# Down-projection of 18 of 22 blocks by one level of Strassen's algorithm, one block pair at a time

**Profiler page.** The page is one execution under the profiler, slowest core; times in us unless marked ns, Lnnn a source line. Parts: engine busy times, 40 slices in busy tenths (PEclk is TensorE's granted clock), DMA queues, the critical chain, the costliest instruction groups (busy, mean ns, idle before and its releaser), DMA issues.

```text
span 1878.3 us, 25402 instructions
## 1 busy us (share of the span) xinstructions
PE 1820.8 (97%) x8928; PEld 1517.3 (81%) x8928; DVE 953.9 (51%) x1422; ACT 666.6 (35%) x1161; POOL 953.1 (51%) x518
## 2 busy tenths in 40 slices
PE   6999999999999999999999999899999999999998
PEld 6788888888887788878878878678888888888887
DVE  5355454100014766774355544777777877832212
ACT  7422223211013666621133322644444444432212
POOL 6833433445663677534432322677777777543320
PEclk9999999999999999999999999999999999999999
DMA  6511111344321888373222133233334343464312
GB/s 256 202 45 34 34 34 55 126 167 145 101 79 35 302 314 303 113 269 112 91 67 67 57 113 122 81 116 124 128 112 133 109 134 115 161 242 135 101 45 90
DMA packets 72668, 237.97 MB, mean 127 GB/s; under 512 B 6800, under 2 KB 17168, under 8 KB 69264
## 3 DMA queue, kind: packets, MB, share of 16 engines
q1 hardware_dynamic: 48720, 159.31, 25.9%
q10 hardware_dynamic: 23872, 77.60, 11.1%
HBM read 172.93 MB, written 63.96 MB: 126 GB/s over the span
## 4 chain that ended last, share of the span: by engine, by line
PE 65%; POOL 12%; issue 12%; DVE 5%; ACT 4%; DMA 1%; POOLq 0%; SPq 0%; ACTq 0%; DVEq 0%
PE ps L584 19%; PE ps L589 19%; PE ps L590 19%; POOL wl L514 8%; POOL zB L521 2%; PE ps L962 2%; ACT prow L1611 2%; PE ps L939 1%; DVE aneg L2322 1%; PE ps L1291 1%; PE ps L1293 1%; PE ps L1292 1%; DMA raw<-in_slabs 1%; PE ps L1090 0%; POOL wl L475 0%
## 5 line engine op out<-in xcount | busy, mean ns | idle before, releaser
L482 POOL TENSOR_SCALAR wh<-raw 128x1024 fp32r<-128x1024 f32 x76 | 211.8, 2787 | 512.8 <-PE ps L584 500.7
L584 PE MATMUL ps<-uh,wh 128*128 128x512 f32 (+1 forms) x576 | 228.3, 396 | 2.4 <-issue 2.4
L590 PE MATMUL ps<-uh,wl 128*128 128x512 f32 (+1 forms) x576 | 225.4, 391 | 0.0
L589 PE MATMUL ps<-ul,wh 128*128 128x512 f32 (+1 forms) x576 | 225.1, 391 | 0.0
L484 POOL TENSOR_TENSOR wl<-raw,wh 128x1024 fp32r<-128x1024 f32 x76 | 183.3, 2412 | 6.4
L514 POOL TENSOR_TENSOR wl<-raw,wh 128x512 fp32r<-128x512 f32 x88 | 140.4, 1616 | 34.3 <-ACT wh L1304 34.3
L501 POOL TENSOR_TENSOR over_rings<-over_rings 128x512 f32<-128x512 f32 x88 | 113.2, 1288 | 49.3 <-DMA over_rings<-in_slabs 44.0
L561 POOL TENSOR_TENSOR wl<-raw,wh 128x1024 fp32r<-128x1024 f32 x28 | 71.4, 2550 | 125.7 <-ACT wh L1304 125.7
L1997 DVE SCALAR_TENSOR_TENSOR ya<-zA,sm,ya 128x512 f32<-128x512 f32 x88 | 92.5, 1051 | 83.4 <-ACT ya L1850 76.3
L1997 DVE SCALAR_TENSOR_TENSOR yb<-zB,sm,yb 128x512 f32<-128x512 f32 x88 | 125.9, 1432 | 13.1 <-ACT yb L1850 6.9
L1304 ACT ACTIVATE wh<-raw 128x512 fp32r<-128x512 f32 (+1 forms) x124 | 90.5, 748 | 109.6 <-PE ps L584 78.2
(11 more groups left out here) (439 smaller groups left out, 4866.9 us busy)
## 6 DMA issues: line engine op xcount, KB each, us to landing
raw<-in_slabs SPq DMA_DIRECT2D x134, 512.0 KB, 3.6
over_rings<-in_slabs SPq DMA_DIRECT2D x22, 1024.0 KB, 7.1
s_s<-over_rings SPq DMA_DIRECT2D x22, 1024.0 KB, 4.9
ssm<-s_s SPq DMA_DIRECT2D x22, 512.0 KB, 3.7
raw<-s_s SPq DMA_DIRECT2D x22, 512.0 KB, 4.7
s_f<-yb ACTq DMA_DIRECT2D x22, 512.0 KB, 2.6
fs<-s_f ACTq DMA_DIRECT2D x22, 512.0 KB, 3.8
a<-in_slabs SPq DMA_DIRECT2D x22, 256.0 KB, 2.6
```

Of the source, the lines that this page charges most:

```text
L482: pool.tensor_scalar(wh[:, j, :], raw[:, j % RAWS, :], 1.0, None, ALU.mult).then_inc(S["w_hi"], 1)
L584: l = pe.matmul(o, lh, rh, start=start, stop=False)
L589: pe.matmul(o, lh, rl, start=False, stop=False)
L590: return pe.matmul(o, ll, rh, start=False, stop=stop)
```

**Old kernel.**

- median of three timed runs: 1877.7 us
- the profiled execution, its own time: 1880.26 us
- its span, first to last instruction: 1878.3 us
- PE busy in the span: 1820.8 us (97%)
- DVE, POOL, ACT busy: 953.9, 953.1, 666.6 us
- mean granted clock of TensorE: 0.991 of full speed

**Computes.**

```python
y = RMSNorm(h)                                      # h is 1024 x 1024
a, b = split(causal_dwconv3(y @ w_up) + b_conv)     # w_up is 1024 x 5632; a, b are 1024 x 2816
h = h + (silu(a) * b) @ w_down                      # w_down is 2816 x 1024
return RMSNorm(h) * g_final
```

**Change tried.** The first 18 hidden blocks are taken as nine pairs (block p with block p + 9). A pair's product is a 2 x 2 block product: weights A11 (block p, first 512 output channels), A21 (block p, last 512), A12 and A22 (the same of block p + 9); moving operand B11, B12 (block p, first and last 512 tokens) and B21, B22 (block p + 9). Strassen's algorithm in Winograd's form makes it of seven products.

- **TensorE.** The 864 matmuls of the first three groups become 63 steps (`NSTEP` = 7 products x 9 pairs) of 4 output blocks x 3 = 12 matmuls, 756 in all. All nine pairs of one product follow each other (`TURNS`) and add up in four banks; the products alternate between banks 0 to 3 and 4 to 7. The last group keeps its form; its rows are taken in another order (tokens 512 to 1023 first), and the first two rows in two passes.
- **Weight sums.** During retention SP loads both slab parts of a pair into `dsum` (two transfers of 512 KB in runs of 512 bytes), POOL makes the four sums of 128x512 (L579, the same four as for the up-projection), and SP stores them to DRAM as `s_d` (1 MB). There are nine pairs, one after each of the splits 2 to 10 of retention's slabs. The loops over retention's heads on DVE and ACT are written out.
- **Weights of a step.** SP loads half a slab (256 KB) for each step, 27 straight from the weights and 36 from `s_d`, into four half buffers of `raw`; ACT copies the high part (`step_hi`), POOL subtracts (`step_lo`), 128x512 each, into eight half slots.
- **Moving operand of a step.** ACT loads the four quarters of the nine pairs from `s_f` into on-chip memory in transfers of one to eight blocks. For every step ACT makes a high part (`move_hi`) and DVE a low part (`move_lo`) of 128x512, in four buffers `mvh_`, `mvl_`. DVE makes the four sums of the moving operand in place (`sum_t1` to `sum_t4`, each 9 times).
- **Collecting.** After each product DVE takes four banks into the residual `hD` or into `ud` (`onto`, 24 instructions for six of the products), ACT copies the first product to `ud`, and DVE adds `ud` to four quarters of the result (`add_u`, 16 instructions). Before, DVE took 48 halves into `hF`.

```diff
+NP = sum(FGROUPS[:-1]) // 2
+TURNS = (VA11, VA12, VS2, VS1, VS3, VS4, VA22)
+NSTEP = len(TURNS) * NP
...
 @@ POOL, retention
-            with pool.Fori(SLAB0["ret"] // SLOTS, SLAB0["mix"] // SLOTS) as i:
-                for j in range(SLOTS):
-                    split(i, j, SLAB0["ret"])
+            for s in range(SLAB0["ret"], SLAB0["ret"] + 3 * SLOTS):
+                split(s // SLOTS, s % SLOTS, SLAB0["ret"])
+                p = s - SLAB0["ret"] - 2
+                if 0 <= p < NP:
+                    t = dsum[p % 2]
+                    pool.wait_ge(S[f"ld_k{p % 2}"], 16 + 48 * (p // 2) + 32)
+                    four_sums(p, t[:, 0, half(0)], t[:, 1, half(0)], t[:, 0, half(1)], t[:, 1, half(1)])
...
 @@ SP, weights of a step
+                elif n > 3:
+                    sp.wait_ge(S["w_ready"], DN0 + n - 3)
...
 @@ PE
+            def step(n):
+                q, p = divmod(n, NP)
+                j, c = place_of(n)
+                pe.wait_ge(S["w_ready"], DN0 + n + 1)
+                pe.wait_ge(S["xT_lo"], X_LO + n + 1)
+                fh_, fl_ = mvh_[:, n % 4, :], mvl_[:, n % 4, :]
+                for m in range(CH):
+                    o = ps[:, 4 * (q % 2) + m, :]
...
+                    pe.matmul(o, wh[:, j, cm], fh_, start=p == 0 and q < 5, ...)
+                    pe.matmul(o, wh[:, j, cm], fl_, ...)
+                    l = pe.matmul(o, wl[:, j, cm], fh_, ...)
+                l.then_inc(S["w_used"], 1)
...
 @@ ACT
+            def move_hi(n):
+                q, p = divmod(n, NP)
+                if n < 4:
+                    act.wait_ge(S["p_done"], NV * (FB - 1) + VA11 + 1)
+                else:
+                    act.wait_ge(S["w_used"], DN0 + n - 3)
...
+                copy(mvh_[:, n % 4, :], moving(n)).then_inc(S["xT_hi"], 1)
...
+            for n in range(4, NSTEP):
+                move_hi(n)
+                if n + 1 < NSTEP:
+                    step_hi(n + 1)
...
 @@ DVE
+            for n in range(5, NSTEP):
+                move_lo(n)
+                if 0 <= n - 12 < NP:
+                    sum_t1(n - 12)
+                if 0 <= n - 15 < NP:
+                    sum_t2(n - 15)
+                    sum_t4(n - 15)
+                if 0 <= n - 24 < NP:
+                    sum_t3(n - 24)
+                if n == 2 * NP + 4:
+                    onto(c11, 1, ALU.add)
+                if n == 2 * NP + 6:
+                    add_u(c11)
+                if n == 3 * NP + 4:
+                    onto(lambda m: ud[:, m, :], 2, ALU.add)
+                if n == 3 * NP + 6:
+                    add_u(c22)
+                if n == 3 * NP + 7:
+                    add_u(c12)
+                if n == 3 * NP + 8:
+                    add_u(c21)
...
```

More of the change, by code:

```diff
@@ L120, in p_at @@
     k = SCALES.index(name)
[L121 to L126, removed]
+    return len(SCALES) * i + k + 1 + 2 * CH
+X_HI, X_LO = 2 * KB + 5 * CH, 2 * KB + 3 * CH
 FIRST = (VA11, VA12, VS2, VS1, VS3, VS4, VA22)
@@ L443, in _ @@
                 c0 += G
[L444 to L459, removed]
@@ new lines, in _ @@
+            for k in range(FGROUPS[-1]):
+                sp.wait_ge(S["w_ready"], DN0 + NSTEP - 1 + k)
+                at = UP_AT[-1] + 2 * FGROUPS[-1]
+                sp.dma_start(raw[:, k % RAWS, :].rearrange("p (m n) -> p m n", m=KB),
+                             slabs[at:at + KB, :, k * P:(k + 1) * P].rearrange("m p n -> p m n")).then_inc(
+                    S[f"ld{k % RAWS}"], 16)
+            for n in range(NT):
+                t = (n + CH) % NT
+                sp.wait_ge(S["o_y"], n + 1)
+                sp.dma_start(out[t * P:(t + 1) * P, :], orows[:, n % 2, :]).then_inc(S[f"out_st{n % 2}"], 16)
@@ L487, in _, with four_sums @@
                 split(s // SLOTS, s % SLOTS, 0, False)
[L488 to L496 removed]
+            def four_sums(n, a11, a12, a21, a22_):
                 for k, (o, p_, q_, op) in enumerate(((a22_, a21, a22_, ALU.add), (a21, a21, a11, ALU.subtract),
@@ new lines, in final_gain @@
+            def final_gain():
+                for b in range(2):
+                    pe.wait_ge(d_free[b], FF_USE0 + 2)
+                for k in range(KB):
+                    l = pe.transpose(ps[:, 4 + k // CH, k % CH * P:(k % CH + 1) * P],
+                                     smc("g_final", k).to_broadcast([P, P]), ident)
+                l.then_inc(S["rb_t"], 1)
+            for n in range(NSTEP):
+                if n == 2 * NP + 6:
+                    final_gain()
+                step(n)
@@ L1460, in order @@
                 new(y_std, 0)
-            order(0, lambda j, b: evac(0, j, b))
-            with act.Fori(1, RH) as h:
+            for h in range(RH):
+                if h == RH - 1:
+                    for q in range(2):
+                        act.wait_ge(S[f"ld_k{q}"], PAIR_LD[q])
                 order(h, lambda j, b: evac(h, j, b))
@@ L1766, in _ @@
                     head_v(j + 1)
-            LD0 = 16 * ((DN0 - KB) // RAWS)
             def v_hi(n, v):
@@ L2208, in order @@
                 new(norm_y, 0)
-            order(0)
-            with dve.Fori(1, RH) as h:
+            for h in range(RH):
                 order(h)
```

493 lines of the change are left out of this document (297 added, 196 removed).

**Effect.** The edit saved 0.65% of the run time.

The changed kernel takes **1867.3 us** (median of 15 runs, 1860.2 to 1876.3) against 1879.8 us of the kernel before in the same session (15 runs): a ratio of 0.9935, 95% interval 0.9921 to 0.9948. That is 12.2 us less by the ratio (12.5 by the medians), where 16.1 were forecast. 1867.3 lies inside the range of 1855 to 1873 and 5.7 us above the forecast of 1861.6; of these 5.7, 2.1 are the kernel before, which took 1877.7 us in the three runs that the forecast started from, and 3.6 are gain that is missing. The profiled execution took 1873.9 us with a span of 1872.1, so it is one of the longer ones.

What follows compares the result with a forecast made beforehand. PE was taken to bound the kernel, busy 97% of the span. Terms -25.2 (matmuls) + 8.1 (DVE/POOL waits) + 0.5 (first steps) + 0.5 (retention) = -16.1 from 1877.7 gave 1861.6 us, range 1855 to 1873.

Steps and rivals of the forecast that it cites:

- Matmuls, -25.2 us: Down-projection's 18 blocks: 756 matmuls at 2.72 us per twelve, with transposes 172.4 us against 197.6, so 25.2 us less.
- Waits for DVE and POOL, 8.1 us: Down-projection steps 15 to 36: PE waits 8.1 us, about two thirds around steps 20 to 25, the rest at 35 and 36.
- turn-taking: Down-projection: DVE and POOL alternate, one subtraction of each fitting in 1.71 us, 0.19 less than 1.30 + 0.60.
- a rule of whole lengths: Trainium skill's rule for DVE and POOL: whichever issues first fully blocks the other; taken to mean a 19.4 us wait.
- the second rival: Down-projection: whole lengths block, so PE waits 13 to 19.4 us; 1873 us, from 1867 on; chance 0.18.
- First steps, 0.5 us: Down-projection's start: DVE still finishing the last block's work, its low part due at 13.6 us; 0.5 us wait, 0 to 3.
- Retention, 0.5 us: Retention: POOL's weight sums fit its idle time, PE's cost 0.5 us, near the lower end.
- the bound of 11.6: Retention: upper bound if each of nine sums holds PE by one POOL instruction, 9 x 1.29 = 11.6 us.
- if retention's slabs come later: Sign in the new profile that the forecast is wrong; it expected retention's slabs to start as before.
- Less waiting (0 to 3 us): Down-projection, first rival: DVE and POOL pass more easily, PE waits 0 to 3 us; 1853.5 to 1856.5 us; chance 0.15.
- the third, retention: Retention, third rival: sums cost up to 11.6 us on top of the forecast, up to 1872.7 us; chance 0.08.
- The weight ring: Down-projection, fourth rival: half-buffer reloads land too late; at 10.6 us each, 41 us of cost, 1893 us; chance 0.04.

Runs made afterwards that it cites:

- e4: Changed kernel with POOL's low parts of the down-projection's weights cut from 512 columns to 4 in all 63 steps; 1856.0 us, ratio 0.9869.
- e5: The changed kernel once more, unaltered, on the chip of e6 and e7; 1868.8 us, ratio 0.9937.
- e3: Changed kernel with retention's weight sums four splits later, behind splits 6 to 14, loads and stores moved along; 1861.5 us, ratio 0.9901.
- e6: Changed kernel with DVE's sums and adds of the down-projection moved to other steps, same work in all; 1860.9 us, ratio 0.9908.
- e1: Kernel before plus only retention's weight sums with their loads and stores, read by nobody, old down-projection kept; 1884.5 us, ratio 1.0033.
- e7: Changed kernel with the edits of e6 and e3 together; 1856.4 us, ratio 0.9881.
- e8: e7 with one set of four bank reads in two halves and the first sums one step earlier; 1855.5 us, ratio 0.9860.

**Why the prediction came out as it did.**

**The forecast was right in kind, and its gain was 3.9 us too large** (16.1 against 12.2). One term was wrong, retention; that the time still lies in the range is owed to the range's width.

- **Matmuls, -25.2 us: right.** 0.2267 us each, and e4's stage of 172.3 us is the count.
- **Waits for DVE and POOL, 8.1 us: right in size, cause and place.** By the starts 4.7 us ahead of steps 20 to 23 and 1.9 ahead of 36, 6.6 in all, and none after (5.8 in e5, 7.3 in e3); e4 shows that the collisions are the cause, e6 that they cost through backlog. What the term lacked is the clock: 1.4 us at half speed behind the longest wait. With it the term measures 8.0. That this meets the 8.1 so closely is luck, since the working had no clock in it.
- **How the two engines pass each other.** The prediction set turn-taking against a rule of whole lengths. The rows after show that these are one thing: an instruction is held until the other is through (2.55 us for 0.41; 1.78 for 0.69). The 19.4 us of the second rival came from adding up lengths of single instructions, 0.69 and 1.30, which contain starts and ends that overlap; the spacing of 0.60 is what counts. The rule stood, the price that was made from it did not.
- **First steps, 0.5 us: right**, 0.83 ahead of step 5.
- **Retention, 0.5 us: wrong.** 6.4 us in the first profile, 1.8 to 5.9 in others, +6.2 (3.0 to 9.6) in the timed runs of e1, below the bound of 11.6. The step that failed is "Ahead of each split it idles 8.8 to 10.6 us": the row was from 141 to 157 us, and the sums begin at 83, where the kernel before has none until 95 and no idle time of that size until 102. The prediction's own sign of being wrong, "if retention's slabs come later", came true. The reason given for the low end, that splits hold POOL already and PE stays busy, was of the same part. e3 shows that the sentence is true of the place that the row was read from, and that there the term would have been right: no added wait.
- **Rivals.** Less waiting (0 to 3 us) did not happen, nor did whole lengths (13 to 19.4). Of the third, retention, about half happened on top of the forecast. The weight ring did not run dry: no wait in the stage ends on POOL or a transfer.

The sum with the measured terms, -25.2 + 8.0 + 0.8 + 6.2, is -10.2, and another 0.9 us of the stage's 9.7 lies in small delays that no term has; the timed runs say -12.2, with an interval of -14.9 to -9.8. Since e1's 6.2 may be 3.0 to 9.6, the two agree within the noise. What stays open is why the second wait in retention comes in some executions only, and whether the 3.1 us at half clock in untouched stages have to do with it: they are in the first profile and in e5, which have the wait, but not in e4, which has it too.

**What to carry to other kernels.**

Idle time of an engine is read at the very instructions beside which new work is put: a stage that fills a ring at its start has none there, however regular it looks later. Where two engines block each other, give each collision its price and add up the backlog step by step against the lead; e6 and e3 moved the same work, unchanged in amount, and took off 7.9 and 5.8 us by the medians. A wait of PE costs more than its length when the clock falls behind it, which here it did behind some waits and not behind others.

**What the runs showed of the chip that was not expected.**

- A VectorE addition of 256 columns with both inputs on chip takes 0.41 us alone and 2.55 us when it is issued 0.07 us behind a GpSimd subtraction of 1024 columns: the short instruction pays the long one's length.
- TensorE's clock fell to half behind waits of 2.57 us (down-projection) and 2.10 us (retention), and the cost was 1.4 and about 1.7 us. The length of the wait does not decide it alone: the clock stayed at 1.00 behind retention's 3.42 us in the same execution and behind the 2.56 us of e3, as it did behind the 1.77 us ahead of step 36 and e7's 1.79.
- One program's price for the same collisions is not one number: with the same early sums, retention was longer than before by 6.5, 5.9 and 5.3 us in three profiled executions (the first one, e5 and e4) and by 1.8 in two (e1 and e6), the half clock at its start taken off; with late sums (e3, e7, e8) by nothing.
